# A mixture-of-experts block: norming fifteen experts' sums beside the last expert, and writing its 80 rows over them

## The edit

The expert loop keeps its order to the end (gate 15, down 14, up 15, down 15). The sums of experts 0 to 14 are loaded into buffers that the ring no longer needs, normed, gated, added to `x1` and stored as the output while the last expert runs. `x1` is also stored to DRAM, and the 80 rows of the last expert are gathered from it and from `f_rows`. The last expert's result is added to these 80 rows in SBUF; they are normed and finished apart (context rows first) and scattered over the stored output. TensorE does the last up product strip by strip, context strip first, and the last down product first for the context strip and then for the latent strips. VectorE makes the last strip's hidden rows between the second and the third tile of sums.

```diff
-    for e in range(NEXP - 2):
+    for e in range(NEXP - 1):
         order += one("g", e + 1) + one("d", e) + one("u", e + 1)
-    return order + one("g", NEXP - 1) + one("u", NEXP - 1) + one("d", NEXP - 2) + one("d", NEXP - 1)
+    return order + one("d", NEXP - 1)
...
         loads(range(LATE + RAW, len(CHUNKS)))
 
-        sync.wait_ge(f_add, 16 * NEXP)
         for t in range(TILES):
-            sync.dma_start(facc[:, t, :], f_rows[t * P:(t + 1) * P, :]).then_inc(f_in[t], 16)
-
+            sync.dma_start(x1_rows[t * P:(t + 1) * P, :], x1[:, t, :]).then_inc(xn2_out, 16)
+        sync.wait_ge(f_add, 16 * LAST)
+        sync.wait_ge(xg_rd, LAST)
+        for t in range(TILES):
+            sync.dma_start(facc[t], f_rows[t * P:(t + 1) * P, :]).then_inc(f_in[t], 16)
         for t in range(TILES):
             sync.wait_ge(fin_y, t + 1)
...
+        def last_up():
+
+            pe.wait_ge(hid_rd, 3 * LAST)
+            for n, s in enumerate(LAST_STRIPS):
+                for k in range(KT):
+                    g = CHUNK_AT["u", LAST, k]
+                    w = expert_landed(pe, g) if n == 0 else ring[g % RING]
...
+        def last_down():
+
+            pe.wait_ge(ye_rd, 4 * LAST)
+            pe.wait_ge(ht_rd, 3 * LAST + 1)
+            w = []
+            for c in range(8):
+                w.append(expert_landed(pe, CHUNK_AT["d", LAST, c]).rearrange("p (j n) -> p j n", j=2))
+                last = down_ctx(LAST, c, w[c])
+            last.then_inc(x_used, 1)
+            pe.wait_ge(ht_rd, 3 * LAST + 3)
+            for c in range(8):
+                last = down_lat(LAST, c, w[c])
+            last.then_inc(x_used, 7)
...
+        def out_row(n, f, g, x, part, gate):
+
+            at = S_FIN + n
+            if f is not g:
+                tt(g, f, gate, ALU.mult)
+            dve.wait_ge(fin_sq, n + 1)
+            rstd_start(sm[part, at:at + 1], sm[part, at:at + 1], D)
+            roots[1] += 1
+            if f is g:
+                step(tt(g, f, gate, ALU.mult))
+            dve.wait_ge(root_out, roots[1])
+            stt(f, g, sm[part, at:at + 1], x, ALU.mult, ALU.add).then_inc(fin_y, 1)
+
+        last_hidden(0)
+        last_hidden(1)
         for t in range(TILES):
...
+            if t == 2:
+                last_hidden(2)
+            out_row(t, facc[t], facc[t], x1[:, t, :], slice(0, P), g2_row[t // 4])
...
+        own_slots = bass.IndirectOffsetOnAxis(ap=slot_tok[0:SLOTS, LAST:LAST + 1], axis=0)
+        pool.wait_ge(xn2_out, 16 * 2 * TILES)
+        expert_used(pool, "u", LAST)
+        nc.gpsimd.indirect_dma_start(x1_sel[0:SLOTS, :], None, x1_rows[:, :], own_slots).then_inc(xg_in, 16)
+        pool.wait_ge(f_add, 16 * LAST)
+        nc.gpsimd.indirect_dma_start(f_sel[0:SLOTS, :], None, f_rows[:, :], own_slots).then_inc(xg_in, 16)
+        pool.wait_ge(out_y, 16 * TILES)
+        pool.wait_ge(fin_y, TILES + 1)
+        nc.gpsimd.indirect_dma_start(
+            y_ctx[:, :], bass.IndirectOffsetOnAxis(ap=slot_tok[0:CAP_C, NEXP:NEXP + 1], axis=0), f_sel[CAP_L:SLOTS, :], None,
+        ).then_inc(f_add, 16)
+        pool.wait_ge(fin_y, TILES + 2)
+        nc.gpsimd.indirect_dma_start(
+            y_lat[:, :], bass.IndirectOffsetOnAxis(ap=slot_tok[0:CAP_L, LAST:LAST + 1], axis=0), f_sel[0:CAP_L, :], None,
+        ).then_inc(f_add, 16)
```

More of the change, by code:

```diff
@@ L60 @@
 PLACE = {who: p for p, who in enumerate(LANDING)}
-G_BANKS, U_BANKS, D_BANKS, LAST_D_BANKS = (0, 1, 2), (3, 6, 7), (4, 5), (0, 1)
+G_BANKS, U_BANKS, D_BANKS = (0, 1, 2), (3, 6, 7), (4, 5)
+LAST_STRIPS = (2, 0, 1)
 GATE_AT = (16, 0, 32)
@@ L91, in build @@
 def build(nc, x_ctx, x_lat, vectors, state_ret, ada_w, ada_b, norm_mix_post, norm_ffn_post, w_in, lru_wa, lru_wi,
-          w_out, router_w, exp_gate, exp_up, exp_down, consts, decay, xi_rows, rope, y_ctx, y_lat, new_lru, new_ret, xn2_rows, f_rows):
+          w_out, router_w, exp_gate, exp_up, exp_down, consts, decay, xi_rows, rope, y_ctx, y_lat, new_lru, new_ret, xn2_rows, x1_rows, f_rows):
     ctx = ExitStack()
@@ L110, in build @@
     rw = sb("rw", [P, KT, NEXP])
-    slot_tok = sb("slot_tok", [P, NEXP], U32)
+    slot_tok = sb("slot_tok", [P, NEXP + 1], U32)
     xs_t = sb("xs_t", [P, 2 * KT * SLOTS + 80])
@@ L154, in build @@
     xn2 = region(5120, TILES, D)
-    facc = region(10240, TILES, D)
+    facc = [late[:, 0, 0:D], late[:, 0, D:], late[:, 2, 0:D], late[:, 2, D:], region(5120, D)]
+    f_sel, x1_sel, f_gated = late[:, 3, 0:D], late[:, 3, D:], late[:, 5, 0:D]
     ring = ([raw[:, i, :] for i in range(RAW)] + [late[:, i, :] for i in LATE_ORDER]
@@ L174, in build @@
     hidT = [region(7168, 512), region(7680, 512), region(17920, 512)]
-    last_hidT = [xs_t[:, 0:512], xs_t[:, 512:1024], region(5120, 512)]
     yc = rows[0:64, 0:512]
@@ L228, in build @@
         "slots_ready", "slots_ps", "slot_tokens_ready", "zeros_ready"))
-    xn2_out, xg_in = sem("xn2_rows_out"), sem("gathered_rows_in")
-    f_zero, f_add = sem("f_rows_zeroed"), sem("f_rows_added")
+    xn2_out, xg_in = sem("token_rows_out"), sem("gathered_rows_in")
+    f_zero, f_add = sem("f_rows_zeroed"), sem("rows_scattered")
     f_in = [sem(f"f_rows_in{t}") for t in range(TILES)]
@@ L406, in _ @@
         loads(range(LATE + RAW, len(CHUNKS)))
-        sync.wait_ge(f_add, 16 * NEXP)
         for t in range(TILES):
-            sync.dma_start(facc[:, t, :], f_rows[t * P:(t + 1) * P, :]).then_inc(f_in[t], 16)
+            sync.dma_start(x1_rows[t * P:(t + 1) * P, :], x1[:, t, :]).then_inc(xn2_out, 16)
[3 more added lines that the diff above has]
+            sync.dma_start(facc[t], f_rows[t * P:(t + 1) * P, :]).then_inc(f_in[t], 16)
         for t in range(TILES):
             sync.wait_ge(fin_y, t + 1)
-            sync.dma_start(y_lat[t * P:(t + 1) * P, :] if t < 4 else y_ctx, region(5120, TILES, D)[:, t, :]).then_inc(out_y, 16)
+            sync.dma_start(y_lat[t * P:(t + 1) * P, :] if t < 4 else y_ctx, facc[t]).then_inc(out_y, 16)
         sync.wait_ge(out_lru, 16)
@@ L417, in _ @@
         sync.wait_ge(out_y, 16 * TILES)
+        sync.wait_ge(f_add, 16 * (LAST + 2))
     @block.scalar
@@ L432, in _, with root @@
         roots = [0]
-        def root(at, n=TILES):
+        def root(at, n=TILES, part=slice(0, P)):
             roots[0] += 1
             act.wait_ge(root_in, roots[0])
-            nc.scalar.activation(sm[:, at:at + n], sm[:, at:at + n], ACT.Sqrt).then_inc(root_out, 1)
+            nc.scalar.activation(sm[part, at:at + n], sm[part, at:at + n], ACT.Sqrt).then_inc(root_out, 1)
         root(S_RSTD)
@@ L705, in result @@
         def result(e):
-            lat, own = (psum[b] for b in (LAST_D_BANKS if e == LAST else D_BANKS))
+            lat, own = (psum[b] for b in D_BANKS)
             expert_used(act, "d", e)
@@ L717, in _ @@
         silu(0)
-        for e in range(LAST - 1):
+        for e in range(LAST):
             silu(e + 1)
             result(e)
[L721 to L725, removed]
+        act.wait_ge(yc_ev, 2 * LAST)
         nc.scalar.activation(sm[:, S_O:S_O + 1], sm[:, S_O:S_O + 1], ACT.Sqrt).then_inc(act_step, 1)
@@ L731, in _ @@
                 act.wait_ge(fin_sq, t)
-            else:
-                act.wait_ge(x1_sq, TILES)
-            nc.scalar.activation(region(15360, D), facc[:, t, :], ACT.Square, accum_out=sm[:, S_FIN + t:S_FIN + t + 1]).then_inc(fin_sq, 1)
+            nc.scalar.activation(ye, facc[t], ACT.Square, accum_out=sm[:, S_FIN + t:S_FIN + t + 1]).then_inc(fin_sq, 1)
             root(S_FIN + t, 1)
+        own = psum[D_BANKS[1]]
+        act.wait_ge(x_used, CHUNK_AT["d", LAST, 0] + 1)
+        for hf in range(2):
+            nc.scalar.copy(yc[32 * hf:32 * hf + CAP_C, :], own[64 + 32 * hf:64 + 32 * hf + CAP_C, :]).then_inc(yc_ev, 1)
+        for i, part in enumerate((slice(CAP_L, SLOTS), slice(0, CAP_L))):
+            at = S_FIN + TILES + i
+            act.wait_ge(ye_rd, 4 * LAST + i + 1)
+            act.wait_ge(fin_sq, TILES + i)
+            nc.scalar.activation(ye[part, :], f_sel[part, :], ACT.Square, accum_out=sm[part, at:at + 1]).then_inc(fin_sq, 1)
+            root(at, 1, part)
     @block.tensor
@@ L1114, in gate_up, with down_lat, down_ctx @@
                 last.then_inc(x_used, 1)
+        def last_up():
[4 more added lines that the diff above has]
+                    w = expert_landed(pe, g) if n == 0 else ring[g % RING]
+                    at = XS_AT[LAST % 2] + k * SLOTS + 32 * s
+                    for i in range(4):
+                        last = mm(psum[U_BANKS[s]][32 * i:32 * i + 32, :], xs_t[:, at:at + 32], w[:, i * 512:(i + 1) * 512],
+                                  start=(k == 0), stop=(k == KT - 1))
+                last.then_inc(x_used, 1 if n < 2 else KT - 2)
+        def down_lat(e, c, w):
+            for j in range(2):
+                cols = slice(32 * (2 * c + j), 32 * (2 * c + j) + 32)
+                for hf in range(2):
+                    for s in range(2):
```

(77 more changed lines are left out.)

## The program it belongs to

```python
probs = jax.nn.softmax((h @ router_w).astype(jnp.float32), axis=-1)
gate, idx = lax.top_k(jnp.swapaxes(probs, 1, 2), cap)
xs = h[b_idx, idx]
hid = jax.nn.silu(jnp.einsum('becd,edf->becf', xs, wg)) * jnp.einsum('becd,edf->becf', xs, wu)
ye = jnp.einsum('becf,efd->becd', hid, wd) * gate[..., None].astype(h.dtype)
return jnp.zeros_like(h).at[b_idx, idx].add(ye)
...
x = x + g2 * _rms_norm(f, lp['norm_ffn_post'])
```

## Where the time went without the edit

| what | value |
|---|---|
| median of 3 runs | 1456.2 us (1453.38 to 1457.93) |
| the profiled execution | 1452.85 us, span 1451.0 us |
| TensorE busy | 1357.1 us, 94% of the span |
| mean granted TensorE clock | 0.968 |
| VectorE, ScalarE busy | 416.0 us, 228.0 us |
| bytes moved | 479.82 MB, mean 331 GB/s |
| DMA share and rate, 1380 to 1400 us | 0.99, 410 GB/s |
| DMA share and rate, 1400 to 1420 us | 0.41, 144 GB/s |
| issues of the last two weight chunks | from 1383.17 us, over 4.31 us |

### One profiled run, no edit

How to read it: one execution, slowest core, us unless ns; L and a number is a source line. 1 busy time by engine, 2 the same in 40 slices (tenths; PEclk the granted TensorE clock), 3 DMA queues, 4 the chain that set the end, 5 groups by cost and what they waited for, 6 DMA issues and landing times.

```text
span 1451.0 us, 24230 instructions
## 1 busy us (share of the span) xinstructions
PE 1357.1 (94%) x11054; PEld 633.9 (44%) x11054; DVE 416.0 (29%) x787; ACT 228.0 (16%) x386; POOL 123.8 (9%) x76
## 2 busy tenths in 40 slices
PE   4899998979959999999999999999999999999992
PEld 2687776647833333333333333333333333333330
DVE  4546654542561221202123020230202113020014
ACT  5323444321420001010000100001010000100002
POOL 1222431211000000000000000000000000000000
PEclk9999999989969999999999999999999999999996
DMA  9521121675489999999999999999999999999984
GB/s 356 186 91 58 58 73 33 228 259 217 190 344 398 421 402 421 400 408 416 399 421 402 417 407 403 420 403 420 400 400 420 403 420 400 411 412 413 421 323 154
DMA packets 91507, 479.82 MB, mean 331 GB/s; under 512 B 11534, under 2 KB 13834, under 8 KB 42252
## 3 DMA queue, kind: packets, MB, share of 16 engines
q1 hardware_dynamic: 82466, 458.79, 78.5%
q0 software_dynamic: 3072, 10.49, 3.0%
q10 hardware_dynamic: 5866, 8.99, 1.9%
HBM read 464.59 MB, written 13.64 MB: 330 GB/s over the span
## 4 chain that ended last, share of the span: by engine, by line
PE 86%; DVE 5%; DMA 4%; ACT 2%; POOL 1%; issue 1%; SPq 0%; ACTq 0%; POOLq 0%; DVEq 0%
PE bank L1112 45%; PE bank L1131 15%; PE bank L1136 8%; PE bank L355 4%; PE bank L356 4%; PE bank L357 4%; PE bank L754 1%; DMA raw<-in_ada_w 1%; DMA raw<-in_w_out 1%; PE bank L807 1%; PE bank L894 1%; POOL arena L1671 1%; POOL w_lo L300 1%; ACT w_hi L295 1%; PE bank L917 0%
## 5 line engine op out<-in xcount | busy, mean ns | idle before, releaser
L1112 PE MATMUL bank<-late,xs_t 128*32 128x512 f32 x3312 | 359.8, 592 | 0.0
L1112 PEld LDWEIGHTS bank<-late,xs_t 128*32 128x32 f32 x3312 | 130.4, 110 | 225.0 <-issue 225.0
L1112 PE MATMUL bank<-arena,xs_t 128*32 128x512 f32 x1440 | 157.7, 592 | 0.0
L1593 DVE TENSOR_TENSOR arena<-bank,rows 16x512 f32<-16x512 f32 x32 | 21.9, 684 | 466.3 <-ACT rows L713 465.8
L1112 PE MATMUL bank<-raw,xs_t 128*32 128x512 f32 x1392 | 152.9, 592 | 1.0 <-issue 1.0
L1131 PE MATMUL bank<-late,arena 128*32 128x512 f32 x1152 | 138.7, 592 | 0.0
L1581 DVE SCALAR_TENSOR_TENSOR arena<-bank,arena 128x512 f32<-128x512 f32 x48 | 33.1, 745 | 323.3 <-PE bank L1112 323.3
L702 ACT ACTIVATE arena<-bank 128x512 f32<-128x512 f32 x48 | 25.2, 598 | 626.3 <-PE bank L1112 626.3
L1707 POOL DMA_INDIRECT f_rows<-arena,slot_tok x16 | 22.8, 1425 | 939.5 <-ACT arena L715 880.0
L1112 PEld LDWEIGHTS bank<-arena,xs_t 128*32 128x32 f32 x1440 | 56.7, 110 | 97.9 <-issue 97.9
L1112 PEld LDWEIGHTS bank<-raw,xs_t 128*32 128x32 f32 x1392 | 54.7, 110 | 95.2 <-issue 95.2
(11 more groups left out here) (238 smaller groups left out, 1232.9 us busy)
## 6 DMA issues: line engine op xcount, KB each, us to landing
late<-in_exp_gate SPq DMA_DIRECT2D x74, 1024.0 KB, 25.2
late<-in_exp_down SPq DMA_DIRECT2D x74, 1024.0 KB, 26.0
late<-in_exp_up SPq DMA_DIRECT2D x64, 1024.0 KB, 26.0
raw<-in_exp_up SPq DMA_DIRECT2D x34, 1024.0 KB, 26.1
arena<-in_exp_up SPq DMA_DIRECT2D x30, 1024.0 KB, 24.0
arena<-in_exp_gate SPq DMA_DIRECT2D x30, 1024.0 KB, 28.0
raw<-in_exp_down SPq DMA_DIRECT2D x30, 1024.0 KB, 26.5
raw<-in_ada_w SPq DMA_DIRECT2D x24, 1024.0 KB, 8.8
```

The source lines that it names most:

```text
L1112: last = mm(psum[banks[s]][32 * i:32 * i + 32, :], xs_t[:, at:at + 32], w[:, i * 512:(i + 1) * 512], start=(k == 0), stop=(k == KT - 1))
L1593: tt(ye[CAP_L:SLOTS, hf * 512:(hf + 1) * 512], own[at, :], yc[at, :], ALU.add).then_inc(ye_rd, 1)
```

## On the chip

Run time stayed within half a per cent, up by 0.33%.

| | before | changed |
|---|---|---|
| median, 10 runs each | 1457.03 us (1453.38 to 1458.58) | 1461.73 us (1458.34 to 1464.71) |
| profiled execution | 1452.85 us, span 1451.0 us | 1464.71 us, span 1462.9 us |

The ratio is 1.0033, with a 95% interval of 1.0021 to 1.0045: the change costs about 4.7 us.

What follows compares the result with a forecast made beforehand. TensorE was taken to set the pace, ending near 1446 instead of 1422.7 us after waiting for hidden rows; 5, 4.5 and 0.7 us follow, a span of 1456, so 1461 us. It predicted 1460 us, range 1446 to 1471.

Steps and rivals of the forecast that it cites:

- The loads of the sums wait behind the weights and the stores in one hardware queue: SyncE's queue at the end: last weight chunk lands near 1413, x1 stores take about 6.5 us, first sums near 1421.
- VectorE does two tiles before the last strip's hidden rows, and TensorE waits for them: Last expert: two tiles of sums on VectorE (4.1 + 2.8 us) put the last strip's hidden rows near 1429.5.
- TensorE waits about 15 us and restarts on the lower clock, 3 us more: Before TensorE's last 64 matmuls (13.7 us at full clock): idle about 15 us, 3 us added, end near 1446.
- After TensorE 5 us to the finished rows, then 4.5 us and 0.7 us: Latent part after TensorE's last product: 5 us to finished rows, 4.5 us to the scatter's landing, 0.7 us to the end.
- The sum: Whole kernel: a span of 1456 against 1451.0, so a time of 1461 against 1456.2 us.
- the outcome given the largest chance: Whole kernel: slower by over 0.3%, chance 0.47, against 0.28 for within 0.3% and 0.25 for faster.
- if the tiles really ran beside the last expert, the span would end near 1434: Tail after TensorE: tiles, loads and stores leave it; adds and scaling (about 6 us) and a scatter (about 4.5 us) enter.
- The branch to the other side: SyncE's queue less full than reckoned: first sums land by 1408 us, TensorE hardly waits, time about 1446 us.

## Afterwards

### Why the prediction was right, and where its steps were off

The main cause of the 4.7 us: the change puts 2.6 MB of new stores (x1, written to DRAM so that the last expert's 80 rows can be gathered from it) into a DMA stream that is full until the last weights have landed, and puts the loads of the sums behind both. The sums of the first fifteen experts land 37.8 us after the start of expert 14's scatter, and everything that was to run beside the last expert starts there. With the stores alone left out, and the 80 rows gathered from other rows of the same size, the sums landed 6.2 us earlier. The final stretch, from the start of expert 13's scatter to the end, fell by 6.5 us (134.1 to 127.5 us; 128.1 us before the change), and the time was that of before (ratio 0.9997, 0.9977 to 1.0018).

Two other single edits on the same chain of waits also took most of the loss away. With the loads of the sums in ScalarE's own queue the final stretch was 129.6 us and the ratio 0.9991 (0.9973 to 1.0010). With the last strip's hidden rows made ahead of VectorE's tiles of sums it was 129.6 us and 1.0012 (0.9991 to 1.0033). So the loss is a chain: full queue, late sums, tiles ahead of the hidden rows, TensorE waiting.

Point by point:

- **The loads of the sums wait behind the weights and the stores in one hardware queue.** Right, and shown: issued from ScalarE's own queue they landed 21 us earlier. The stores were put at 6.5 us; without them the sums landed 6.2 us earlier. The forecast was 1421 us for the first tile. It came at 1428.4 in a trace that ran 6.0 us late from before its first scatter on, so 1422.4 on the forecast's scale.
- **VectorE does two tiles before the last strip's hidden rows, and TensorE waits for them.** Right in kind: hidden rows forecast at 1429.5, measured at 1436.5, which is 1430.5 on the forecast's scale. With the hidden rows made first TensorE ended 15.1 us earlier, yet the final stretch fell by only 4.4 us, as VectorE's tiles still began with the landing.
- **TensorE waits about 15 us and restarts on the lower clock, 3 us more.** The wait was 12.1 us; its length does not enter the sum, which goes by the time of the hidden rows. The restart cost 2.9 us (16.6 us for the 13.7 us of the product; 13.9 us where it did not idle first). The granted clock was 0.50 from 1430 to 1440 us and 0.90 from 1440 to 1450 us. The Trainium skill, "TensorE: Matmul & The Clock Gate", section "What's actually happening", says that the throttled state is the default and that activity releases it; the trace agrees, with 0.50 at the restart and 0.90 in the next 10 us.
- **What the sum left out on TensorE: the last up product strip by strip.** It took 30 us instead of 20.6, by waits for weights of up to 2.1 us and a granted clock of 0.71 and 0.78. That it did not spoil the sum is due to the wait behind it, and that is luck, for the forecast does not mention it: with the old order put back the final stretch moved by 0.4 us.
- **After TensorE 5 us to the finished rows, then 4.5 us and 0.7 us.** 4.6 us (1453.1 to 1457.7) and 5.2 us (1457.7 to 1462.9).
- **The sum.** The span was to grow by 5 us; the final stretch grew by 5.9, and the medians differ by 4.7. The rise is 0.33% with an interval of 0.21 to 0.45%, so it is a rise, but that it is one of over 0.3%, the outcome given the largest chance, is not settled.
- **A step that failed: "if the tiles really ran beside the last expert, the span would end near 1434".** That would be a final stretch of 111 us. With the loads of the sums in their own queue the tiles were over 98.5 us into it, and it was still 129.6 us, as the gather of the 80 rows waited for the x1 stores. With the stores moved ahead too it was 132.7 us, as the last weight chunk came 6.7 us later. The step held TensorE's end fixed, 99.8 us after expert 13's scatter, and counted only what came off the tail. In none of the seven kernels with the change did TensorE end before 109.2 us. The weights had nothing to spare (the DMA share was 1.01 from 1300 to 1380 us before the change), and the bytes of the overlapped work travel in their time.
- **The branch to the other side failed with it: first sums by 1408 us, TensorE hardly waiting, about 1446 us.** With the loads of the sums in ScalarE's queue the first tile was there 78.2 us after expert 13's scatter, 1401 us on the forecast's scale, and TensorE waited for no hidden rows. The median was 1455.1 us, beside 1455.4 us for the kernel before.

What stays open: whether an order that holds the last strip's hidden rows first, the sums in their own queue and no x1 stores at once would beat the kernel before. It was not run.

### What to carry to other kernels

When the DMA engines are busy all the time up to the last weight, work moved beside the last weights brings its bytes along. Moving the bytes chooses who waits for them. Here the loads of the sums in a second queue made the last weights later and still won 4.5 us of the final stretch; the stores moved ahead of the weights won 1.1 us, and both moves together 1.4 us, with the time in both cases that of the changed kernel. Leaving the stores out won most, 6.5 us, and even that only gave back the time of before. Before overlapping a tail, look at the share of the DMA engines in the stretch that is to hide it, and at what shares its queue. And where one in-order engine serves both the critical product and the filler work, put the product's part first: a single line was worth 4.4 us of the final stretch here.

### What the runs showed of the hardware

- After the full stretch the rate does not fall to nothing at once but stands near one half. This is the DMA view from 1400 to 1425 us of the kernel whose x1 stores were spread over the weight stream, busy tenths and GB/s in 40 slices:

```profile
DMA  9999999999999999999997665544445878995445
GB/s 419 419 446 446 433 433 419 433 433 419 406 400 433 393 400 406 419 433 393 419 406 302 262 262 243 229 210 210 210 210 210 249 256 295 223 301 170 177 190 203
```

The rate goes from about 420 to 210 GB/s while the sums are still on their way. It looks as if about half of the DMA engines were behind the others and the landing were theirs, but the profile has no row by DMA engine, so this is an inference. It fits that the last weight chunk of before is reckoned to land near 1413 us (issued at about 1386, 27.2 us to landing), while the DMA share was already at 0.41 from 1400 to 1420 us.

- Issuing into a queue that has work waiting took SyncE longer. In the changed kernel, behind the last weights, it spent 13.2 us on issuing the five stores of x1 and 2.1 us on most of the loads of the sums; the same five loads were issued in 2.3 us before the change, with nothing ahead of them. That the full queue itself holds the issuer is an inference.
- The granted clock fell during short waits too. It averaged 0.71 from 1390 to 1400 us in the changed kernel, where TensorE stood 1.42, 1.41 and 2.14 us waiting for weights between its matmuls.
- A loaded DMA stream did not catch up. With the five x1 stores issued between 518 and 1045 us and the loads of the sums in ScalarE's queue, the last weight chunk landed 6.7 us later than with the stores behind all weights. The DMA share before the change was 1.01 from 1300 to 1380 us, at 413 to 420 GB/s.
- The part up to the first scatter, which the change leaves as it was but for one small VectorE instruction, took from 519.5 to 525.5 us in eight traces (520.2 to 525.5 in the seven with that instruction). A difference of spans of 6 us between two single traces says nothing until a common point is subtracted.
